# Building one-hot rows token by token in the expert-gate stage of a decoder layer

## The chip, the core and the metric

The kernel runs as one program on one core of a Trainium2 chip. The metric is device time in microseconds (us) of that core. Engines are named as in the profile: PE (TensorE), PEld (its weight load), DVE (VectorE), ACT (ScalarE), POOL (GpSimd), SP (the queue that issues most of the loads).

## The reference, cut to what matters

One layer of a hybrid decoder runs over 592 tokens; the last part, PEER, looks up experts. For each of 576 tokens there are 8 heads, and each head picks 16 of 128 × 128 experts by a first index (0 to 127), a second index (0 to 127) and a softmax gate:

```python
idx  = jnp.take_along_axis(cidx, pos, axis=-1)       # first index * 128 + second index
gate = jax.nn.softmax(sv, axis=-1)
act  = gelu(einsum('nd,nhkd->nhk', hb, u[idx]))
out  = einsum('nhk,nhkd->nd', gate * act, v[idx])
```

The kernel computes the activation of every expert for every token, so it needs the gates as a dense matrix: for one token a 128 × 128 table with the gate at (second index, first index) of each of its 128 picks, and zero elsewhere. The change is in how these tables are made.

## The kernel before

Everything is written out by hand, engine by engine, with semaphores; no scheduler reorders anything. PE runs products over 352 weight tiles of 128 columns (line 392): each is 48 matmuls of 288 columns, since both operands are split into a high and a low part in fp32r and three of the four cross products are summed. POOL splits each weight tile first: `w_hi` (line 365), then `w_lo` (line 368). It may start on tile n when PE has finished tile n-2.

The tiles of `peer_u` come in three parts: 52 plain ones, then 72 tiles that carry the gate work, then 4 plain ones. In each of the 72 tiles PE inserts two **quads** (at k = 2 and k = 6 of 8 steps). A quad serves 4 tokens; there are 144 quads. For one token PE multiplies a one-hot matrix by a gated one-hot matrix (line 624): `oh2` holds, for each of the token's 128 picks (on partitions), a one-hot row of the second index; `oh1` holds a one-hot row of the first index times the gate, once with the gate's high part and once with its low part, 256 columns in all. The result lies in PSUM as a high and a low table and has to be added up.

For a quad the work around PE is:

- DVE `one_hots` (lines 1426 to 1438): one compare for `oh2`, one compare for `row1`, and one multiply of `row1` by the high gates into `oh1`, each over 4 × 128 columns.
- ACT `gated` (line 911): `row1` times the low gate into the other half of `oh1`, one instruction for each token.
- ACT `gates_out` (line 921): the low table out of PSUM into the staging buffer `gst`, laid out (expert, token), so that neighbours of a row lie 64 bytes apart.
- DVE `gather_gates` (lines 1445 and 1448): the first 8 experts of the sum into `c_gate`, then the whole sum, `gst` plus the high table in PSUM, back into `gst`. Its end (`bank_read`) lets PE write the same PSUM banks again, two quads later.

DVE makes the one-hot rows 3 quads ahead, in a ring of 4 buffers. Its program order in the loop is: gather quad n, one-hots of quad n+3, gather quad n+1, and so on. ACT also takes the gelu of each tile out of PSUM (line 887) and sends `gst` to memory after every 4 quads (line 931).

Of the kernel before, what the change touches and what calls it, by code (L numbers as in the profile page):

```python
# [99 lines left out]
def build(nc, xT, trunk, up, down, cols, masks, ident, reset, segmask, iota, wgl, wg, gates, keys, conv0, h0,  # L100
# [99 lines left out]
    row1 = [at(f"row1{i}", [P, QT, NK], F32, s3 + 45568 + 2048 * i) for i in range(RING)]  # L200
    gst = [at(f"gst{i}", [P, NK, GB], F32, s3 + 24576 + 8192 * i) for i in range(2)]
    g_hi = at("g_hi", [P, TO], F32R, s3 + 40960)
# [69 lines left out]
    def c_(name, k=0):  # L272
# [42 lines left out]
    gparts_done, oh_done, ohg_done, g_mm, g_part, g_first = (  # L315
        sem(n) for n in ("gparts_done", "oh_done", "ohg_done", "g_mm", "g_part", "g_first"))
# [7 lines left out]
    with blk as b:  # L324
# [54 lines left out]
        def _(pe):  # L379
# [277 lines left out]
        def _(act):  # L657
# [286 lines left out]
            act.wait_ge(gparts_done, 2)  # L944
            for q in range(AHEAD - 1):
                gated(q, q)
            up_tiles(i0, i0 + LOOP2 - 1, gates_out, store_gates)
            up_tiles(i0 + LOOP2 - 1, i0 + LOOP2, lambda j, i: gates_out(j, i + (LOOP2 - 1), False),
                     lambda j, i: store_gates(j, i + (LOOP2 - 1)))
# [36 lines left out]
        def _(dve):  # L986
# [470 lines left out]
            for q in range(AHEAD):  # L1457
                one_hots(q, q, wait=False)
# [125 lines left out]
```

## Time and profile before

| | |
|---|---|
| median of 3 runs | 2764.07 us (2762.41 to 2767.46) |
| span of the profiled execution, first to last instruction | 2764.7 us |
| PE / DVE / POOL / ACT busy, share of the span | 92% / 64% / 48% / 28% |
| stage with the gate quads (72 tiles) | from about 1251 us to about 1908 us |

The profiled execution's own time is its span of 2764.7 us; no other time of it is given, and it lies among the three runs. The chain that ended last runs over PE for 64% and over DVE for 18%, so for most of the span PE sets the pace, and there is a part where DVE does. Busy shares are means over the whole span, so the stage has to be read by itself.

### The profile page before, as it was taken

What the parts mean: (1) busy time and instruction counts of PE and PEld (TensorE: products, weight loads), DVE (VectorE), ACT (ScalarE), POOL (GpSimd) and SP (SyncE); (2) the same over time, 40 slices, a digit from 0 to 9 for tenths busy, and PEclk for the clock granted to TensorE, in tenths of its full rate; (3) what the DMA queues carried; (4) which work ended last, traced back from release to release, by engine and by line L of the source; (5) the groups of instructions that cost most, each with busy time, mean ns of one, the idle gap of its engine ahead of it and who ended that gap; (6) DMA issues with size and microseconds to landing.
All of it is one profiled execution on the core that took longest, in us unless ns stands there. A gap on an engine that the chain in (4) does not pass through costs nothing.

```text
span 2764.7 us, 49075 instructions
## 1 busy us (share of the span) xinstructions
PE 2550.1 (92%) x18535; PEld 2487.8 (90%) x18535; DVE 1759.4 (64%) x2757; ACT 781.8 (28%) x1330; POOL 1323.2 (48%) x708
## 2 busy tenths in 40 slices
PE   6999999879989999998888888888999999999997
PEld 5999998769979999997877878788999999999997
DVE  6325425758652899948888888888455464464463
ACT  3113203641110111115665666664011010010111
POOL 3543412435544566663434343434555555555553
PEclk9999987989999999999999999999999999999998
DMA  3122232133212333334343434344945546546521
GB/s 128 62 76 75 99 118 96 70 131 111 99 54 70 113 127 130 123 131 146 142 155 147 149 136 152 149 150 153 294 149 185 183 152 201 171 152 211 160 79 62
DMA packets 179550, 365.45 MB, mean 132 GB/s; under 512 B 10384, under 2 KB 88848, under 8 KB 174624
## 3 DMA queue, kind: packets, MB, share of 16 engines
q1 hardware_dynamic: 52416, 189.36, 19.9%
q10 hardware_dynamic: 127072, 175.21, 18.7%
q8 instruction: 46, 0.75, 0.1%
q14 instruction: 16, 0.13, 0.0%
HBM read 274.72 MB, written 89.80 MB: 132 GB/s over the span
## 4 chain that ended last, share of the span: by engine, by line
PE 64%; DVE 18%; ACT 8%; issue 7%; ACTq 2%; DVEq 1%; POOL 0%; DMA 0%; POOLq 0%
PE ps L392 58%; DVE row L1431 5%; DVE oh L1431 4%; ACT gst L921 2%; ACT oh L911 2%; ACT ast L887 1%; PE ps L531 1%; PE ps L580 1%; ACTq L889 1%; PE ps L523 1%; ACT L887 1%; PE ps L476 1%; DVE c_gate L1445 1%; DVE gst L1448 1%; DVE rr L1237 1%
## 5 line engine op out<-in xcount | busy, mean ns | idle before, releaser
L365 POOL TENSOR_SCALAR w_hi<-w_raw 128x1024 fp32r<-128x1024 f32 x352 | 399.2, 1134 | 1385.0 <-issue 1034.6
L368 POOL TENSOR_TENSOR w_lo<-w_raw,w_hi 128x1024 fp32r<-128x1024 f32 x352 | 924.0, 2625 | 29.4
L392 PE MATMUL ps<-n_hi,w_hi 128*128 128x288 f32 x2048 | 437.3, 294 | 4.4 <-POOL w_lo L368 3.7
L392 PE MATMUL ps<-c_hi,w_hi 128*128 128x288 f32 x2048 | 438.8, 295 | 0.0
L392 PE MATMUL ps<-n_hi,w_lo 128*128 128x288 f32 x2048 | 437.3, 294 | 0.0
L392 PE MATMUL ps<-n_lo,w_hi 128*128 128x288 f32 x2048 | 436.7, 294 | 0.0
L392 PE MATMUL ps<-c_lo,w_hi 128*128 128x288 f32 x2048 | 435.7, 294 | 0.0
L392 PE MATMUL ps<-c_hi,w_lo 128*128 128x288 f32 x2048 | 434.9, 293 | 0.0
L1478 DVE TENSOR_TENSOR x<-x,ps 128x576 f32<-128x576 f32 x128 | 93.7, 750 | 411.2 <-PE ps L392 411.2
L392 PEld LDWEIGHTS ps<-n_hi,w_hi 128*128 128x128 f32 x2048 | 326.5, 188 | 6.0 <-POOL w_lo L368 4.9
L392 PEld LDWEIGHTS ps<-c_lo,w_hi 128*128 128x128 f32 x2048 | 329.6, 187 | 0.0
L392 PEld LDWEIGHTS ps<-n_lo,w_hi 128*128 128x128 f32 x2048 | 328.4, 188 | 0.0
L392 PEld LDWEIGHTS ps<-n_hi,w_lo 128*128 128x128 f32 x2048 | 328.1, 188 | 0.0
L392 PEld LDWEIGHTS ps<-c_hi,w_lo 128*128 128x128 f32 x2048 | 327.2, 188 | 0.0
L392 PEld LDWEIGHTS ps<-c_hi,w_hi 128*128 128x128 f32 x2048 | 327.0, 188 | 0.0
L961 ACT ACTIVATE c_hi<-c_act 128x576 fp32r<-128x576 f32 x128 | 87.9, 687 | 683.1 <-DVE c_act L1469 682.2
L392 PE MATMUL ps<-h_hi,w_hi 128*128 128x288 f32 (+1 forms) x1024 | 230.4, 307 | 20.7 <-ACT ga L836 18.2
L911 ACT ACTIVATE oh<-row,g_lo 128x128 fp32r<-128x128 f32 x576 | 182.0, 388 | 190.7 <-DVE row L1431 190.7
L392 PE MATMUL ps<-h_lo,w_hi 128*128 128x288 f32 (+1 forms) x1024 | 225.2, 302 | 0.0
L392 PE MATMUL ps<-h_hi,w_lo 128*128 128x288 f32 (+1 forms) x1024 | 223.5, 300 | 0.0
L624 PE MATMUL ps<-oh,oh 128*128 128x256 f32 x576 | 104.0, 303 | 102.7 <-DVE gst L1448 101.4
L392 PEld LDWEIGHTS ps<-h_hi,w_hi 128*128 128x128 f32 x1024 | 170.1, 195 | 27.2 <-ACT ga L836 20.6
(234 smaller groups left out, 3682.3 us busy)
## 6 DMA issues: line engine op xcount, KB each, us to landing
w_raw<-in_up SPq DMA_DIRECT2D x128, 512.0 KB, 3.2
w_raw<-in_down SPq DMA_DIRECT2D x128, 512.0 KB, 3.3
w_raw<-in_trunk SPq DMA_DIRECT2D x96, 512.0 KB, 3.2
act_scratch<-ast ACTq DMA_DIRECT2D x128, 288.0 KB, 2.1
c_act<-act_scratch ACTq DMA_DIRECT2D x16, 2304.0 KB, 10.0
gate_scratch<-gst ACTq DMA_DIRECT2D x36, 1024.0 KB, 4.0
c_gate<-gate_scratch ACTq DMA_DIRECT2D x15, 2304.0 KB, 18.8
sig_scratch<-stg ACTq DMA_DIRECT2D x24, 288.0 KB, 2.1
```

The source lines that it names most:

```text
L365: nc.gpsimd.tensor_scalar(w_hi[j % 2][:, :, :], w_raw[j][:, :, :], 1.0, 1.0, ALU.mult, ALU.mult).then_inc(w_hi_done, 1)
L368: nc.gpsimd.tensor_tensor(w_lo[j % 2][:, :, :], w_raw[j][:, :, :], f(w_hi[j % 2][:, :, :]), ALU.subtract).then_inc(w_split, 1)
L392: last = nc.tensor.matmul(ps[:, 2 * p + a, 0:w], wt[:, k, :], act[:, k, t0 + a * w:t0 + (a + 1) * w], start=k == 0 and part == 0, stop=k = ...
L476: last = nc.tensor.matmul(ps[0:w, 4 + turn % 4, h * P:h * P + w], z[:, zk, c * P:c * P + w], z[:, h, c * P:c * P + w], start=True, stop=True)
L523: last = nc.tensor.matmul(ps[:, 4, g * 64 + s * DEC:g * 64 + (s + 1) * DEC], st_s[s % SB][:, h, d * P:(d + 1) * P], qk[:, h, t0:t0 + DEC], ...
L624: last = nc.tensor.matmul(ps[:, 4 + 2 * (q % 2) + t // 2, (t % 2) * 2 * P:(t % 2 + 1) * 2 * P], oh2[q][:, t, :], oh1[q][:, t, :, :].rearra ...
L887: A(halves(ast[j][:, :]), opair(j % 2), ACT.Gelu).then_inc(pair_free[j % 2], 1)
L911: last = A(oh1[q][:, t, 1, :], row1[q][:, t, :], ACT.Copy, scale=g_lo[:, ds(n * QT + t, 1)])
L921: A(gates_, parts[:, :, 1, :], ACT.Copy).then_inc(g_part, 1)
L961: A(c_hi[gg][:, k, :], c_act[gg][:, k, :], ACT.Copy).then_inc(c_hi_done, 1)
L1431: last = V.tensor_tensor(buf[:, :, :], iot[:, :].unsqueeze(1).to_broadcast([P, QT, NK]), chT[:, side, ds(n * QT, QT)].unsqueeze(2).to_broa ...
L1478: V.tensor_tensor(halves(x[:, d, META:]), halves(x[:, d, META:]), opair(d % 4), ALU.add).then_inc(d_free[d % 4], 1)
```

## The change

DVE no longer compares and multiplies over 4 × 128 columns with tensor operands. For each token it issues three instructions of 128 columns with one tensor input (the row of numbers 0 to 127) and [128, 1] operands, one value for each partition: a compare for `oh2`, a fused compare-and-multiply by the high gate, and a fused compare-and-multiply by the low gate. `row1` goes, and with it ACT's four scalings for each quad. ACT copies the low table densely into a new buffer `g_part_lo` (two of them) and DVE adds both tables into `gst`, so `gst` is only written. The wait for the staging buffer's store (`g_stored`) moves from ACT to DVE. DVE's loop is unrolled over all 144 quads. The wait for the last gather stands ahead of the first `prepare` of the next stage.

```diff
             def gate_quad(q, n):
-                pe.wait_ge(oh_done, 2 * n + 2)
-                pe.wait_ge(ohg_done, n + 1)
+                pe.wait_ge(oh_done, n + 1)
                 pe.wait_ge(bank_read, n + (CT - 1))
...
-            def gates_out(j, i, more=True):
+            def low_parts(j, i):
                 for q in (2 * j, 2 * j + 1):
-                    if q % BQ == 0:
-                        act.wait_ge(g_stored[q // BQ], i * 16 + 16)
                     act.wait_ge(g_mm, i * 2 * BQ + (q + 1))
-                    gates_, parts = quad_views(q)
-                    A(gates_, parts[:, :, 1, :], ACT.Copy).then_inc(g_part, 1)
-                    if more or q + AHEAD - 1 < 2 * BQ:
-                        gated((q + AHEAD - 1) % RING, i * 2 * BQ + (q + AHEAD - 1))
+                    parts = quad_views(q)[1]
+                    A(g_part_lo[q % 2][:, :, :], parts[:, :, 1, :], ACT.Copy).then_inc(lo_out, 1)
...
-            def one_hots(q, n, wait=True):
-                if wait:
+            def one_hots(n):
+                q = n % RING
+                if n >= RING:
                     dve.wait_ge(g_mm, n - (RING - 1))
-                for buf, side in ((oh2[q], 1), (row1[q], 0)):
-                    last = V.tensor_tensor(buf[:, :, :], iot[:, :].unsqueeze(1).to_broadcast([P, QT, NK]),
-                                           chT[:, side, ds(n * QT, QT)].unsqueeze(2).to_broadcast([P, QT, NK]),
-                                           ALU.is_equal)
+                for t in range(QT):
+                    k = n * QT + t
+                    V.tensor_scalar(oh2[q][:, t, :], iot[:, :], chT[:, 1, k:k + 1], None, ALU.is_equal)
+                    V.tensor_scalar(oh1[q][:, t, 0, :], iot[:, :], chT[:, 0, k:k + 1], f(g_hi[:, k:k + 1]),
+                                    ALU.is_equal, ALU.mult)
+                    last = V.tensor_scalar(oh1[q][:, t, 1, :], iot[:, :], chT[:, 0, k:k + 1], g_lo[:, k:k + 1],
+                                           ALU.is_equal, ALU.mult)
                 last.then_inc(oh_done, 1)
-                dve.wait_ge(oh_done, 2 * n + 1)
-                V.tensor_tensor(oh1[q][:, :, 0, :], row1[q][:, :, :],
-                                f(g_hi[:, ds(n * QT, QT)]).unsqueeze(2).to_broadcast([P, QT, NK]), ALU.mult
-                                ).then_inc(oh_done, 1)
...
+            def gather_gates(n):
+                dve.wait_ge(lo_out, n + 1)
+                b, q = n // BQ, n % (2 * BQ)
+                if n % BQ == 0:
+                    dve.wait_ge(g_stored[b % 2], 16 * (b // 2 + 1))
                 gates_, parts = quad_views(q)
-                V.tensor_tensor(c_gate[0][...], gates_[:, :, 0:E1G], parts[:, :, 0, 0:E1G], ALU.add).then_inc(g_first, 1)
-                dve.wait_ge(g_first, n + 1)
-                V.tensor_tensor(gates_, gates_, parts[:, :, 0, :], ALU.add).then_inc(bank_read, 1)
+                V.tensor_tensor(c_gate[0][...], parts[:, :, 0, 0:E1G], g_part_lo[q % 2][:, :, 0:E1G], ALU.add)
+                V.tensor_tensor(gates_, parts[:, :, 0, :], g_part_lo[q % 2][:, :, :], ALU.add).then_inc(bank_read, 1)
...
+            for n in range(BQ * NGB):
+                gather_gates(n)
+                if n + AHEAD < BQ * NGB:
+                    one_hots(n + AHEAD)
```

On DVE, from one gather to the next in the last pass of the loop, before (`oh_119` is a buffer of `oh2`, `oh_123` one of `oh1`; `chT` holds the picks' indices and gates):

```order
L1445 TENSOR_TENSOR c_gate_157<-gst_128,ps 128x4x8 [waits g_part]
L1448 TENSOR_TENSOR gst_128<-gst_128,ps 128x4x128 [waits g_first]
L1431 TENSOR_TENSOR oh_119<-iot,chT 128x512 [waits g_mm]
L1431 TENSOR_TENSOR row_127<-iot,chT 128x512
L1436 TENSOR_TENSOR oh_123<-row_127,g_hi 128x4x128 [waits oh_done]
L1445 TENSOR_TENSOR c_gate_157<-gst_128,ps 128x4x8 [waits g_part]
```

and now, cut after the second of the four tokens (the same three rows come twice more before the next gather):

```order
L1431 TENSOR_TENSOR c_gate_155<-ps,g_part_lo_127 128x4x8 [waits lo_out]
L1433 TENSOR_TENSOR gst_124<-ps,g_part_lo_127 128x4x128
L1416 TENSOR_SCALAR oh_116<-iot,chT 128x128 [waits g_mm]
L1417 TENSOR_SCALAR oh_120<-iot,chT,g_hi 128x128
L1419 TENSOR_SCALAR oh_120<-iot,chT,g_lo 128x128
L1416 TENSOR_SCALAR oh_116<-iot,chT 128x128
L1417 TENSOR_SCALAR oh_120<-iot,chT,g_hi 128x128
L1419 TENSOR_SCALAR oh_120<-iot,chT,g_lo 128x128
```

The order of gather and one-hots stays; three instructions with two tensor inputs became twelve with one, and the gather waits for ACT's copy alone.

On ACT, around one tile's two quads, before, in the last pass of the loop (`ast` takes the gelu):

```order
L921 ACTIVATE gst_128<-ps 128x4x128 [waits g_mm]
L911 ACTIVATE oh_120<-row_124,g_lo 128x128 [waits oh_done]
L911 ACTIVATE oh_120<-row_124,g_lo 128x128 x3
L921 ACTIVATE gst_128<-ps 128x4x128 [waits g_mm]
L911 ACTIVATE oh_121<-row_125,g_lo 128x128 [waits oh_done]
L911 ACTIVATE oh_121<-row_125,g_lo 128x128 x3
L887 ACTIVATE ast_142<-ps 128x576 [waits a_stored1,tile_done]
```

and now, in the loop:

```order
L911 ACTIVATE g_part_lo_126<-ps 128x512 [waits g_mm]
L909 REGISTER_ALU
L911 ACTIVATE g_part_lo_127<-ps 128x512 [waits g_mm]
L884 REGISTER_ALU
L886 ACTIVATE ast_140<-ps 128x576 [waits a_stored1,tile_done]
```

Two copies and eight scalings for each tile became two copies; ACT no longer waits for DVE's one-hot rows.

## Rows read from the trace of the kernel before

**Rows 1.** Busy time by stretch: plain tiles, then gate tiles; the first line names columns.

```profile
core 0: us, PE busy (x) PEld busy (x) DVE busy (x) ACT busy (x) POOL busy (x), PEclk, DMA share, GB/s
905.00:1240.00 335.00, 331.26 (x2496) 329.92 (x2495) 285.60 (x1028) 49.91 (x64) 210.43 (x103) 1.00 0.36 125
...
1401.00:1474.00 73.00, 61.16 (x446) 58.40 (x446) 63.63 (x80) 43.98 (x92) 29.06 (x16) 1.00 0.39 147
```

**Rows 2.** Waits of PE and DVE, 1252 to 1910 us: total us, times, longest us.

```profile
PE ps L624 <- DVE gst L1448: 101.4, 86, 1.6
...
DVE c_gate L1445 <- ACT gst L921: 59.0, 52, 2.1
```

**Rows 3.** Timeline of DVE, one gate tile: start us, us, engine, line, instruction [idle before].

```profile
1896.29 1.03 DVE L1448 TENSOR_TENSOR gst<-gst,ps 128x512 f32<-128x512 f32 x1
1897.22 0.68 DVE L1431 TENSOR_TENSOR oh<-iot,chT 128x512 fp32r<-128x512 f32 x1
1897.82 0.69 DVE L1431 TENSOR_TENSOR row<-iot,chT 128x512 f32<-128x512 f32 x1
...
1899.34 0.21 DVE L1445 TENSOR_TENSOR c_gate<-gst,ps 128x32 f32<-128x32 f32 x1
1899.59 1.12 DVE L1448 TENSOR_TENSOR gst<-gst,ps 128x512 f32<-128x512 f32 x1
1900.62 0.88 DVE L1431 TENSOR_TENSOR oh<-iot,chT 128x512 fp32r<-128x512 f32 x1
1901.42 2.88 DVE L1431 TENSOR_TENSOR row<-iot,chT 128x512 f32<-128x512 f32 x1
...
1905.18 1.07 DVE L1448 TENSOR_TENSOR gst<-gst,ps 128x512 f32<-128x512 f32 x1
```

**Rows 4.** Timeline of PE, ACT and POOL in the same tile.

```profile
1897.38 0.74 PE L624 MATMUL ps<-oh,oh 128*128 128x256 f32 x4 [1.32 <-DVE gst L1448]
...
1898.22 1.09 ACT L921 ACTIVATE gst<-ps 128x512 f32<-128x512 f32 x1 [0.97 <-PE ps L624]
...
1899.90 1.06 POOL L365 TENSOR_SCALAR w_hi<-w_raw 128x1024 fp32r<-128x1024 f32 x1 [5.04 <-PE ps L392]
1901.04 2.71 POOL L368 TENSOR_TENSOR w_lo<-w_raw,w_hi 128x1024 fp32r<-128x1024 f32 x1
```

**Rows 5.** Timeline of DVE, instructions with a per-partition operand (`col`) in a row.

```profile
568.10 0.28 DVE L1197 SCALAR_TENSOR_TENSOR xpad<-xpad,col 128x64 f32<-128x64 f32 x1
568.29 0.77 DVE L1232 TENSOR_TENSOR ii<-ii,xpad 128x592 f32<-128x592 f32 x1
...
2755.99 5.92 DVE L1504 SCALAR_TENSOR_TENSOR yraw<-x,col,rstd 128x576 f32<-128x576 f32 x8
```

**Rows 6.** One-input instructions on DVE: line 1021 (ns min/median/max), one beside POOL.

```profile
L1021 DVE TENSOR_SCALAR hn_raw<-x,col x8: 520/523/2630, 5.1 to 23.8; 128x592 f32<-128x592 f32 x8
...
722.31 0.72 DVE L1315 TENSOR_SCALAR xg<-x,col 128x576 f32<-128x576 f32 x1
...
721.67 1.04 POOL L365 TENSOR_SCALAR w_hi<-w_raw 128x1024 fp32r<-128x1024 f32 x1 [2.45 <-issue]
```

**Rows 7.** Timeline of DVE and POOL: short instructions in a row when POOL comes.

```profile
239.04 0.42 DVE L1102 TENSOR_TENSOR zed<-zed,qk 128x256 f32<-128x256 f32 x1
239.38 1.26 DVE L1101 TENSOR_TENSOR zed<-zed,qk 128x256 f32<-128x256 f32 x1
...
239.15 1.21 POOL L365 TENSOR_SCALAR w_hi<-w_raw 128x1024 fp32r<-128x1024 f32 x1 [6.43 <-PE ps L392]
```

**Rows 8.** Lines by themselves: ns min/median/max, first and last start us.

```profile
L921 ACT ACTIVATE gst<-ps x144: 1012/1067/1100, 1257.9 to 1907.4; 128x512 f32<-128x512 f32 x144
...
L1448 DVE TENSOR_TENSOR gst<-gst,ps x144: 1009/1084/1141, 1259.3 to 1909.2; 128x512 f32<-128x512 f32 x144
...
L1478 DVE TENSOR_TENSOR x<-x,ps x128: 740/753/756, 1940.4 to 2746.4; 128x576 f32<-128x576 f32 x128
...
L961 ACT ACTIVATE c_hi<-c_act x128: 672/687/696, 1916.2 to 2689.1; 128x576 fp32r<-128x576 f32 x128
```

More of the change, by code:

```diff
@@ L199, in build @@
     oh1 = [at(f"oh1{i}", [P, QT, 2, NK], F32R, s3 + 8192 + 4096 * i) for i in range(RING)]
-    row1 = [at(f"row1{i}", [P, QT, NK], F32, s3 + 45568 + 2048 * i) for i in range(RING)]
     gst = [at(f"gst{i}", [P, NK, GB], F32, s3 + 24576 + 8192 * i) for i in range(2)]
+    g_part_lo = [at(f"g_part_lo{i}", [P, QT, NK], F32, s3 + 45568 + 2048 * i) for i in range(2)]
     g_hi = at("g_hi", [P, TO], F32R, s3 + 40960)
@@ L314, in build @@
     a_stored = [sem(f"a_stored{i}") for i in range(4)]
-    gparts_done, oh_done, ohg_done, g_mm, g_part, g_first = (
-        sem(n) for n in ("gparts_done", "oh_done", "ohg_done", "g_mm", "g_part", "g_first"))
+    gparts_done, oh_done, g_mm, lo_out = (
+        sem(n) for n in ("gparts_done", "oh_done", "g_mm", "lo_out"))
     g_stored = [sem(f"g_stored{i}") for i in range(2)]
@@ L943, in _ @@
             act.sem_inc(c_in[0], 16)
[L944 to L949, printed above, removed]
+            up_tiles(i0, i0 + LOOP2, low_parts, store_gates)
             def c_load(gg, g):
@@ L1440, in gather_gates @@
-            def gather_gates(q, n, blkno):
-                dve.wait_ge(g_part, n + 1)
-                gates_, parts = quad_views(q)
-                t0 = QT * (q % BQ)
-                V.tensor_tensor(c_gate[0][:, ds(blkno, 1), :, t0:t0 + QT].rearrange("p o e t -> p (o t) e"),
-                                gates_[:, :, 0:E1G], parts[:, :, 0, 0:E1G], ALU.add).then_inc(g_first, 1)
-                dve.wait_ge(g_first, n + 1)
-                V.tensor_tensor(gates_, gates_, parts[:, :, 0, :], ALU.add).then_inc(bank_read, 1)
@@ L1450, in gate_pass @@
-            def gate_pass(i, more):
-                for q in range(2 * BQ):
-                    gather_gates(q, i * 2 * BQ + q, i * 2 + q // BQ)
-                    if more or q + AHEAD < 2 * BQ:
-                        one_hots((q + AHEAD) % RING, i * 2 * BQ + (q + AHEAD))
-            for q in range(AHEAD):
-                one_hots(q, q, wait=False)
-            with dve.Fori(0, LOOP2 - 1) as i:
-                gate_pass(i, True)
-            gate_pass(LOOP2 - 1, False)
+                for t in range(QT):
[5 more added lines that the diff above has]
+                                           ALU.is_equal, ALU.mult)
@@ new lines, in one_hots @@
+                last.then_inc(oh_done, 1)
+            def gather_gates(n):
[3 more added lines that the diff above has]
+                    dve.wait_ge(g_stored[b % 2], 16 * (b // 2 + 1))
+                gates_, parts = quad_views(q)
+                t0 = QT * (n % BQ)
+                V.tensor_tensor(c_gate[0][:, b, :, t0:t0 + QT].rearrange("p e t -> p t e"),
+                                parts[:, :, 0, 0:E1G], g_part_lo[q % 2][:, :, 0:E1G], ALU.add)
+                V.tensor_tensor(gates_, parts[:, :, 0, :], g_part_lo[q % 2][:, :, :], ALU.add).then_inc(bank_read, 1)
@@ L1464, in prepare @@
+            dve.wait_ge(gparts_done, 2)
+            for n in range(AHEAD):
+                one_hots(n)
+            for n in range(BQ * NGB):
+                gather_gates(n)
+                if n + AHEAD < BQ * NGB:
+                    one_hots(n + AHEAD)
             def prepare(gg, g):
@@ L1484, in _ @@
                 dve.sem_inc(d_free[p], 1)
-            dve.wait_ge(bank_read, CT + BQ * NGB)
             for p in range(2, 4):
```

6 lines of the change are left out of this document (1 added, 5 removed).

## The prediction, made before the changed kernel ran

> **What bounds the kernel now.** I read the busy time by stretch first, then the waits of the gate stage, then one tile of it on all engines. In the plain tiles PE is never short of work: 52 tiles take 335 us, 6.44 us each. In the gate stage eight tiles take 73 us, 9.12 us each, and PE is busy for only 61 of the 73; the granted clock is 1.00 in both [rows 1]. A gate tile is a plain one plus two quads of four matmuls. A plain matmul of 288 columns costs 6.44 / 48 = 0.134 us, one of 256 then 0.12, a quad 0.48: PE alone would need about 7.4 us. Most of the missing 1.7 us are waits at the quads: 101 us in the stage, nearly all for DVE's last addition into `gst`; DVE itself waits 59 us for ACT's copy [rows 2]. So DVE's turn (gather, then one-hots, twice for each tile) sets the pace, and PE waits for it.
>
> One tile shows how. The first turn runs freely: gather until 1897.32, `oh` at 1897.22, `row` 0.60 later, next `c_gate` at 1899.34. The second doesn't: `row` takes 2.88 us where it took 0.69 before [rows 3]. In that time POOL splits a weight tile, and `w_lo` runs from 1901.04 to 1903.75; `row` ends 0.55 us behind it. The gather before it, which reads PSUM, ran under `w_hi` (1899.90 to 1900.96) undisturbed [rows 4]. So an SBUF instruction with two inputs waits until POOL's instruction is over, and one that takes an input from PSUM does not. POOL's start is tied to the cycle: PE's quad follows the gather's end (1897.38), its tile ends a quad and twelve matmuls later, some 2.1 us, and that frees POOL, 2.58 us after the gather's end.
>
> **The change part by part.** Without POOL a turn costs now: one-hots 2.1 us (1897.22 to 1899.34), `c_gate` 0.25 to `gst`, `gst` about 0.98 to the next (0.93 and 1.03) [rows 3]: 3.35 us. DVE's waiting for ACT, 59 us [rows 2] over 72 tiles, is 0.8. So POOL blocks DVE for 9.12 - 6.7 - 0.8 = 1.6 us of a tile now.
>
> *Removed.* The three wide instructions, 2.1 us of DVE for each quad, and four scalings on ACT.
>
> *Added.* Twelve instructions of 128 columns. No row shows one with the same shape, so I build the price. With two tensor inputs 256 columns take 0.42 us and 512 take 0.69 [rows 3, 7], so a column costs 1.05 ns. With one input it is less: line 1021 does 592 columns in 520 ns at its fastest, where 1.05 ns each would be 620 [rows 6]. I take half, as the row at 722.31 has it below (576 columns in 0.32): 128 columns are 0.067 us. On top comes the start of each. Eight instructions in a row with a per-partition operand, 576 columns each, stand (5.92 - 0.81) / 7 = 0.73 us apart [rows 5], which is 0.60 for columns and 0.13 for the start; two wide instructions without such an operand stand 0.60 apart for 512 columns [rows 3], a start of 0.07. And one with such an operand and only 64 columns lets the next begin after 0.19 [rows 5], which is 0.067 + 0.12. I take 0.195 us: 12 x 0.195 = 2.34 us for each quad. Bounds: 0.135 if the operand's fetch is hidden (start 0.07), and for the eight with two operands 0.255 if the second costs as much as the first; I take the value of the nearest rows.
>
> The Trainium skill, "VectorE: DVE Perf Modes", section on the TRN2 errata, gives 58 cycles plus columns over the mode's factor, and advises tiles of 512 elements or more since the fixed part is paid for each instruction. By its figures an instruction would be 122 cycles, an estimate of 0.127 us, and the sum would be about that of the low bound, 2748. Its advice speaks against twelve short instructions for three long ones; the rows above agree with the advice and not with the figure.
>
> *`gst`.* It is now written but not read. ACT, which only writes it, takes 1067 ns where a dense copy of 576 columns takes 687; DVE's addition takes 1084 where a dense one of 576 columns takes 753 [rows 8]. Since ACT pays for the scattered write alone, I leave DVE's at 0.98 us from start to start. Bound: dense, 0.61 us. `c_gate` stays 0.25.
>
> A free turn is then 2.34 + 0.25 + 0.98 = 3.57 us, 0.2 more than now; two are 7.14.
>
> *POOL.* Do the new instructions wait for it? The one-input instruction at 722.31 does: `w_hi` holds until 722.71 and it ends at 723.03, 0.32 after that, just its own columns [rows 6]. And short instructions in a row don't keep POOL out: `w_hi` comes at 239.15 during one of them, and the next takes 1.26 us instead of 0.42 [rows 7]. So POOL gets in at the next gap. The walk, from the end of a gather that PE waits for (t = 0, 1897.32 in the rows): one-hots from -0.10 to 2.24, `c_gate` 2.24, `gst` 2.49, next one-hots due at 3.47. `w_hi` comes at 2.58 and holds until 3.62, under the gather; the first short instruction waits 0.15. It fits into the gap before `w_lo`, which then holds for 2.33 (its 2.71 less the 0.38 it waited for `oh`) [rows 3, 4]. The other eleven wait for all of that. Blocked: 2.5 us. The tile: 7.14 + 2.5 = 9.64 us, against 9.12.
>
> *ACT.* Its copy is needed at t = 2.24. PE's quad starts at 0.06, ACT follows at 0.90 [rows 4] and takes about 0.6 (687 ns less 64 columns): 1.5. So DVE's 59 us of waiting go; but POOL's hold, some 3.4 us of each tile, has to fall somewhere, and what ran under these waits and now meets the one-hots is in the 2.5 us above. ACT's own relief is worth nothing, since nobody waits for ACT then.
>
> *The rest.* The wait for `g_stored`, now on DVE with the one-hots queued behind it, asks for the store of a buffer that was filled four quads, some 18 us, earlier: nothing, and if that store were late, its lateness. Unrolling can't gain a wait, since DVE's waits in the stage name ACT alone [rows 2]; a longer stream could only cost, and I take nothing. The later wait before `prepare` is for DVE's own last addition; four plain tiles of PE cover it. The PE floor of 7.4 stays out of reach.
>
> **Sum.** 72 tiles x (9.64 - 9.12) = +37 us; with the start and the last quads, where the one-hots run out early, I take +36. The profiled execution's span is 2764.7 us, within the runs (median 2764.07), so no correction: 2800 us.
>
> **The rivals.**
> 1. *The short instructions keep off POOL's port (faster).* If they run at one column per cycle they cost 0.195 + 0.067 = 0.262, and need not wait. A turn is 3.14 + 1.23 = 4.37, the tile 8.74: -28 us, 2737. It decides as soon as an unblocked instruction costs under (9.12 / 2 - 1.23) / 12 = 0.278. Against it: both one-input rows [rows 6]; for it: neither has 128 columns or an fp32r output. The Trainium skill, "SBUF — State Buffer", section "Who interferes with whom", says just this: a DVE instruction with at most one SBUF input outside the two-port modes does not contend with GpSimd, and one in such a mode does; the row at 722.31 agrees with the second half, and no row here shows the first.
> 2. *The operand's fetch is hidden, or POOL's hold falls under the gather more often (faster).* At 0.135 the one-hots end at 1.52, the gather at 2.75, `w_hi` blocks 0.87, `w_lo` 2.33: 2 x (1.62 + 1.23) + 3.2 = 8.9, -16 us, 2748. If instead the tile stays blocked for only 1.6 us, it is 8.74: 2737. For it: half of POOL's hold is hidden now. Against it: POOL's start hangs on the gather, as the walk has it, and it puts `w_lo` on the one-hots.
> 3. *The second operand costs as much as the first.* Eight more starts of 0.06: one-hots 2.82, and `w_hi` at 2.58 now falls into them (1.0), `w_lo` under the gather and 1.1 beyond: 2 x (2.82 + 1.23) + 2.1 = 10.2, +77 us, 2842.
> 4. *`gst` becomes dense in price.* A turn is 3.20, `w_hi` blocks 0.52: 6.4 + 2.85 = 9.25, +9 us, 2774. The change would then do for ACT what it says and nothing for the time.
>
> **How the numbers follow.** A measurement of this kernel can tell 0.2%, 5.5 us, from no change. The forecast (2780 to 2825) 0.43; rival 3 0.17; rival 4 0.10, of which half lies within 0.2%; rival 1 0.13; rival 2 0.13; rivals 1 and 4 together (2 x 4.0 = 8.0, 2685) 0.04. Faster 0.30, within 0.2% 0.09 (with a little from the forecast's lower edge), slower 0.61. The range reaches from rival 1 to a little above rival 3: 2736 to 2855. It leaves out rivals 1 and 4 together and the far ends, some 0.1 to 0.15.
>
> **What would show it.** In the new profile: the twelve lines at about 0.2 us from start to start (right), 0.135 (rival 2), 0.25 for two thirds of them (rival 3); one of them for each tile about 2.5 us long, ended with POOL's `w_lo` (right), or none longer than 0.3 (rival 1); `gst` at 1.0 to 1.1 us or 0.7; PE waiting once per tile for `gst`, some 2 us, where 86 waits add to 101 now; no wait of DVE for ACT. Wrong above all would be the start of an instruction with two operands, on which each 0.01 us is worth 24 x 0.01 x 72 = 17 us over twelve, and the place of POOL's hold in the cycle.

## The result, and the profile after

The changed kernel takes 2825.4 us (median of four runs, 2820.6 to 2830.0) where the kernel before takes 2763.7: a ratio of 1.0225, with an interval from 1.021 to 1.024. It is slower by 62 us. The forecast was 2800, in the range 2736 to 2855, with slower as the likeliest sign. The profiled execution is the slowest of the four (2830.0 us, with a span of 2828.2).

All of it comes from the gate stage. Its first gather starts at 1256 us, 3 us earlier than before, and the last addition into `gst` at 1969.4 us, where it was 1909.2 [rows 8]. From first to last gather that is 713 us where it was 650, or 9.9 us for each of the 72 tiles where it was 9.0. Two stretches of the changed kernel, the whole stage and the eight tiles' length that [rows 1] shows, with the same columns:

```profile
1256.00:1969.40 713.40, 588.21 (x3976) 563.51 (x3974) 712.38 (x1980) 172.47 (x248) 252.47 (x142) 0.93 0.36 133
1401.00:1474.00 73.00, 59.08 (x408) 56.23 (x406) 72.94 (x209) 17.15 (x24) 25.23 (x15) 0.95 0.36 129
```

DVE (third sum) is now busy without a gap, 72.94 of 73 us where it was 63.63; ACT fell from 43.98 to 17.15. And the granted TensorE clock, 1.00 in the same stage before, is 0.93 to 0.95. The waits from 1252 to 1972 us, in the order of [rows 2]:

```profile
PE ps L623 <- DVE gst L1433: 124.3, 71, 2.1
...
DVE c_gate L1431 <- ACT g_part_lo L911: 0.5, 1, 0.5
```

DVE's 59 us of waiting for ACT are gone, as the change meant. PE's 71 waits, one for each tile, add to 124 us and are up to 2.1 us long; before, 86 waits added to 101 and none was over 1.6. The chain that ended last goes through DVE for 31% of the span (18% before), and the new lines head it:

```profile
PE ps L392 57%; DVE oh L1417 8%; DVE oh L1419 6%; DVE oh L1416 5%; DVE gst L1433 5%; PE ps L531 1%; PE ps L580 1%; PE ps L476 1%; PE ps L523 1%; DVE c_gate L1431 1%; DVE rstd L1230 1%; DVE rr L1220 1%; DVE rstd L1219 0%; DVE h_lo L996 0%; ACT L745 0%
```

The lines by themselves (ns min/median/max, first and last start), against [rows 8]:

```profile
L1416 DVE TENSOR_SCALAR oh<-iot,chT x576: 251/274/2447, 1247.6 to 1966.1; 128x128 fp32r<-128x128 f32 x192
...
L1417 DVE TENSOR_SCALAR oh<-iot,chT,g_hi x576: 327/334/2576, 1247.8 to 1966.3; 128x128 fp32r<-128x128 f32 x192
...
L1433 DVE TENSOR_TENSOR gst<-ps,g_part_lo x144: 992/1024/1080, 1256.2 to 1969.4; 128x512 f32<-128x512 f32 x144
...
L911 ACT ACTIVATE g_part_lo<-ps x144: 589/598/602, 1251.4 to 1968.7; 128x512 f32<-128x512 f32 x144
```

One tile on DVE (start, us, engine, line), from the gather that PE waits for to the next such gather:

```profile
1514.16 0.20 DVE L1431 TENSOR_TENSOR c_gate<-ps,g_part_lo 128x32 f32<-128x32 f32 x1
1514.26 1.00 DVE L1433 TENSOR_TENSOR gst<-ps,g_part_lo 128x512 f32<-128x512 f32 x1
1515.11 0.26 DVE L1416 TENSOR_SCALAR oh<-iot,chT 128x128 fp32r<-128x128 f32 x1
1515.29 0.34 DVE L1417 TENSOR_SCALAR oh<-iot,chT,g_hi 128x128 fp32r<-128x128 f32 x1
1515.55 0.34 DVE L1419 TENSOR_SCALAR oh<-iot,chT,g_lo 128x128 fp32r<-128x128 f32 x1
1515.80 0.28 DVE L1416 TENSOR_SCALAR oh<-iot,chT 128x128 fp32r<-128x128 f32 x1
...
1517.93 0.21 DVE L1431 TENSOR_TENSOR c_gate<-ps,g_part_lo 128x32 f32<-128x32 f32 x1
1518.03 1.06 DVE L1433 TENSOR_TENSOR gst<-ps,g_part_lo 128x512 f32<-128x512 f32 x1
1518.93 0.27 DVE L1416 TENSOR_SCALAR oh<-iot,chT 128x128 fp32r<-128x128 f32 x1
1519.11 2.42 DVE L1417 TENSOR_SCALAR oh<-iot,chT,g_hi 128x128 fp32r<-128x128 f32 x1
1521.46 0.33 DVE L1419 TENSOR_SCALAR oh<-iot,chT,g_lo 128x128 fp32r<-128x128 f32 x1
...
1523.85 0.19 DVE L1431 TENSOR_TENSOR c_gate<-ps,g_part_lo 128x32 f32<-128x32 f32 x1
1523.95 0.99 DVE L1433 TENSOR_TENSOR gst<-ps,g_part_lo 128x512 f32<-128x512 f32 x1
```

and POOL, in that tile and the next:

```profile
1517.84 1.09 POOL L365 TENSOR_SCALAR w_hi<-w_raw 128x1024 fp32r<-128x1024 f32 x1 [5.36 <-PE ps L392]
1519.01 2.44 POOL L368 TENSOR_TENSOR w_lo<-w_raw,w_hi 128x1024 fp32r<-128x1024 f32 x1
1528.97 1.06 POOL L365 TENSOR_SCALAR w_hi<-w_raw 128x1024 fp32r<-128x1024 f32 x1 [7.51 <-issue]
```

The reader sees four prices here. A compare with one operand is followed by the next instruction after 0.18 to 0.20 us, a fused one with two after 0.25 or 0.26; a token costs 0.71 us, a quad 2.82. `c_gate` takes 0.10 and `gst` 0.85 to 0.90 to the next start. The turn without POOL is 3.77 us (`c_gate` 1514.16 to 1517.93). And the turn with POOL, 5.92 us, has one short instruction of 2.42 us that ends with `w_lo` at 1521.5. `w_hi` starts 2.58 us after the gather's end at 1515.26, and runs under the next gather.

PE over the same time: the quads that wait, and the pairs of matmuls behind them.

```profile
1515.31 0.74 PE L623 MATMUL ps<-oh,oh 128*128 128x256 f32 x4 [1.61 <-DVE gst L1433]
1515.89 0.42 PE L392 MATMUL ps<-n_hi,w_hi 128*128 128x288 f32 x2
...
1524.99 0.91 PE L623 MATMUL ps<-oh,oh 128*128 128x256 f32 x4 [1.93 <-DVE gst L1433]
1525.70 0.68 PE L392 MATMUL ps<-n_hi,w_hi 128*128 128x288 f32 x2
1526.18 0.68 PE L392 MATMUL ps<-n_lo,w_hi 128*128 128x288 f32 x2
...
1528.96 0.43 PE L392 MATMUL ps<-n_lo,w_hi 128*128 128x288 f32 x2
1529.22 0.43 PE L392 MATMUL ps<-n_hi,w_lo 128*128 128x288 f32 x2
```

with busy time and granted clock of these two pieces (the number behind POOL's):

```profile
1515.30:1517.90 2.60, 2.59 (x20) 2.59 (x21) 2.60 (x12) 1.31 (x3) 0.06 (x1) 1.00 0.69 285
1525.00:1529.00 4.00, 4.00 (x19) 4.00 (x20) 4.00 (x16) 0.78 (x2) 0.03 (x1) 0.57 0.00 0
```

After a wait of 1.61 us PE went on at its higher level, 2.4 GHz. After one of 1.93 us it ran at the lower, 1.2 GHz: pairs of matmuls stand 0.48 us apart instead of 0.26, until about 1529. The tile then ends later, and POOL's `w_hi` starts 4.0 us after the gather's end (1524.94) instead of 2.6. Its hold no longer falls under the gather but on the rows behind it. The intervals between one `c_gate` and the next show two kinds of blocked turn: 42 of 5.9 to 6.0 us, and 29 of 6.5 to 6.9, all but the first of these behind a fall of the clock.

The two waits shown don't tell by their length what the clock will do. Of PE's 43 waits of 1.88 to 2.06 us, 29 were followed by the lower level and 14 were not. The 28 waits of 1.1 to 1.6 us, after which it never came, each stand behind a tile that was already slowed, as the one of 1.61 does.

### The profile page after: what moved, and what is told of

The parts are those of the page before. It is cut to its first block, busy times and chain, and to the rows that moved or that the text cites. A ratio compares the mean times of both kernels' runs of the same rounds, so it can differ in the third digit from the quotient of the medians.

```text
span 2828.2 us, 48280 instructions
## 1 busy us (share of the span) xinstructions
PE 2588.1 (92%) x18535; PEld 2526.7 (89%) x18535; DVE 1902.2 (67%) x4053; ACT 559.3 (20%) x756; POOL 1313.8 (46%) x708
## 4 chain that ended last, share of the span: by engine, by line
PE 63%; DVE 31%; ACT 3%; issue 2%; ACTq 1%; POOL 0%; DMA 0%; SPq 0%; DVEq 0%; POOLq 0%
PE ps L392 57%; DVE oh L1417 8%; DVE oh L1419 6%; DVE oh L1416 5%; DVE gst L1433 5%; PE ps L531 1%; PE ps L580 1%; PE ps L476 1%; PE ps L523 1%; DVE c_gate L1431 1%; DVE rstd L1230 1%; DVE rr L1220 1%; DVE rstd L1219 0%; DVE h_lo L996 0%; ACT L745 0%
## 5 line engine op out<-in xcount | busy, mean ns | idle before, releaser
L365 POOL TENSOR_SCALAR w_hi<-w_raw 128x1024 fp32r<-128x1024 f32 x352 | 405.2, 1151 | 1457.6 <-issue 1108.8
L368 POOL TENSOR_TENSOR w_lo<-w_raw,w_hi 128x1024 fp32r<-128x1024 f32 x352 | 908.6, 2581 | 29.4
L392 PE MATMUL ps<-n_hi,w_hi 128*128 128x288 f32 x2048 | 453.3, 303 | 4.5 <-POOL w_lo L368 3.8
L392 PE MATMUL ps<-n_lo,w_hi 128*128 128x288 f32 x2048 | 452.3, 303 | 0.0
L392 PE MATMUL ps<-n_hi,w_lo 128*128 128x288 f32 x2048 | 452.0, 303 | 0.0
L392 PEld LDWEIGHTS ps<-n_hi,w_hi 128*128 128x128 f32 x2048 | 343.6, 197 | 6.0 <-POOL w_lo L368 4.9
L392 PEld LDWEIGHTS ps<-n_hi,w_lo 128*128 128x128 f32 x2048 | 343.4, 196 | 0.0
L392 PEld LDWEIGHTS ps<-n_lo,w_hi 128*128 128x128 f32 x2048 | 343.4, 196 | 0.0
L1417 DVE TENSOR_SCALAR oh<-iot,chT,g_hi 128x128 fp32r<-128x128 f32 x576 | 285.4, 496 | 0.0
L1419 DVE TENSOR_SCALAR oh<-iot,chT,g_lo 128x128 fp32r<-128x128 f32 x576 | 219.8, 382 | 0.0
```

The lines of the kernel that those rows point to most:

```text
L365: nc.gpsimd.tensor_scalar(w_hi[j % 2][:, :, :], w_raw[j][:, :, :], 1.0, 1.0, ALU.mult, ALU.mult).then_inc(w_hi_done, 1)
L368: nc.gpsimd.tensor_tensor(w_lo[j % 2][:, :, :], w_raw[j][:, :, :], f(w_hi[j % 2][:, :, :]), ALU.subtract).then_inc(w_split, 1)
L392: last = nc.tensor.matmul(ps[:, 2 * p + a, 0:w], wt[:, k, :], act[:, k, t0 + a * w:t0 + (a + 1) * w], start=k == 0 and part == 0, stop=k = ...
L1417: V.tensor_scalar(oh1[q][:, t, 0, :], iot[:, :], chT[:, 0, k:k + 1], f(g_hi[:, k:k + 1]), ALU.is_equal, ALU.mult)
L1419: last = V.tensor_scalar(oh1[q][:, t, 1, :], iot[:, :], chT[:, 0, k:k + 1], g_lo[:, k:k + 1], ALU.is_equal, ALU.mult)
```

## The experiments

Two theories stood at the start. The first: a tile is one loop through four engines. From the end of the gather that PE waits for, a quad, twelve matmuls and POOL's two instructions take a fixed time; DVE's rows that are left then follow, and then the next gather. So the second operand's price counts mainly where it stands behind POOL's hold, and PE's lower clock lengthens the fixed part. The rival: DVE is full, so its work simply adds up, wherever it stands, and the clock doesn't matter since PE waits anyway.

### What the second operand costs, and where

Both fused instructions of a token without their multiply:

```diff
-                    V.tensor_scalar(oh1[q][:, t, 0, :], iot[:, :], chT[:, 0, k:k + 1], f(g_hi[:, k:k + 1]),
-                                    ALU.is_equal, ALU.mult)
-                    last = V.tensor_scalar(oh1[q][:, t, 1, :], iot[:, :], chT[:, 0, k:k + 1], g_lo[:, k:k + 1],
-                                           ALU.is_equal, ALU.mult)
+                    V.tensor_scalar(oh1[q][:, t, 0, :], iot[:, :], chT[:, 0, k:k + 1], None, ALU.is_equal)
+                    last = V.tensor_scalar(oh1[q][:, t, 1, :], iot[:, :], chT[:, 0, k:k + 1], None, ALU.is_equal)
```

> The changed kernel with the two gate multiplies left out of its one-hot rows: all twelve instructions of a quad are compares with one per-partition operand. The gates are left out of the computation. Theory (the second operand is fetched at a price of its own, 0.06 to 0.07 us for each of eight instructions): the twelve go from about 2.84 us to 12 x 0.195 = 2.34 us, a free turn of DVE from 3.78 to about 3.3 us; a tile loses about 1 us plus what the lower clock of PE costs, so 70 to 95 us less than the changed kernel, 2730 to 2755 us, a little faster than before. Rival (the loss comes from the number of instructions, from code fetch of the unrolled stream or from POOL's port alone, not from what an instruction does): the two-operand lines were slow for other reasons, the time stays within 15 us of 2825.

It took 2760.7 us (2759.3 to 2764.1; ratio to before 0.9994, 0.9985 to 1.0004), 65 us under the changed kernel, and 6 above the top of the range that was expected. All twelve instructions then stand 0.195 us apart, the price that the forecast had taken. Turns are 3.29 and 5.73 us, and the clock in the stage is 1.00. The edit takes the multiply away together with its operand, so no run shows which of the two is paid for; "the second operand" means both here.

Then the same edit in the even quads alone, whose rows are made in the turn without POOL, and in the odd quads alone (`n % 2 == 1`), whose rows are made in the blocked one:

```diff
                     V.tensor_scalar(oh2[q][:, t, :], iot[:, :], chT[:, 1, k:k + 1], None, ALU.is_equal)
+                    if n % 2 == 0:
+                        V.tensor_scalar(oh1[q][:, t, 0, :], iot[:, :], chT[:, 0, k:k + 1], None, ALU.is_equal)
+                        last = V.tensor_scalar(oh1[q][:, t, 1, :], iot[:, :], chT[:, 0, k:k + 1], None, ALU.is_equal)
+                        continue
```

> The changed kernel, with the two gate multiplies left out of the one-hot rows of the even quads (those quads' gates are all ones, which leaves that part of the computation out): 8 of 12 short instructions take one operand there. These rows are written in the free turn, the one in which POOL doesn't hold DVE up; leaving the multiplies out of both turns gave 2760.7 against 2825. Theory (a tile is one loop: gather, quad, twelve matmuls, POOL's two instructions, the one-hots that are left, gather; time before POOL's start is not on it): the free turn becomes some 0.5 us shorter and the blocked one longer by most of that; 2805 to 2825. Rival (DVE's work simply adds up, whichever turn it is in): half of what both gave, 2785 to 2797.

> The same for the odd quads (their gates are all ones), whose rows are written in the blocked turn, behind POOL's hold. Theory: what stands behind POOL's hold counts in full, so most of what both gave: 8 x 0.065 x 72 = 37 us less than 2825, and more if PE keeps its clock: 2765 to 2790. Rival (DVE's work adds up): as in the even quads, 2785 to 2797.

Even: 2808.0 us (2807.5 to 2810.9), 17 less than the changed kernel. Odd: 2775.7 us (2774.6 to 2776.5), 50 less. The same instructions are worth three times as much behind POOL's hold, so the rival falls: DVE's work doesn't simply add up. The turns say why. In the odd case they are 3.78 and 5.50: the blocked turn lost 0.42 of the 0.52 that eight cheaper instructions save. In the even case the free turn is 3.29, 0.49 shorter, but the blocked one is 6.16 (median, from 5.9 to 6.9), since the gather comes earlier and more of POOL's hold falls behind it. The clock has its part too: it is 1.00 in the odd case and 0.94 in the even one. With the clock at 1.00 throughout, the comparison is between the odd case and the case with both: shortening the free turn by 0.49 there lengthens the blocked one by 0.23 (5.50 to 5.73). So about half of what is saved ahead of POOL's start comes back, not all of it, as the theory in its strict form had it.

### What the clock costs

Fourteen matmuls of 224 columns that add to nothing are put into PE's wait ahead of the second quad:

```diff
+                            if k == 6:
+                                for d in range(14):
+                                    nc.tensor.matmul(ps[:, 2 * (j % 2) + d % 2, HO:HO + 224], w_hi[j % 2][:, k, :],
+                                                     n_hi[:, k, 0:224], start=False, stop=False)
```

> The changed kernel with 14 matmuls of 224 columns into unused columns of PSUM added ahead of the second quad of each tile, where PE waits about 2 us for DVE. They add work for PE and nothing to the result. Theory (PE's granted clock falls to half after some of these waits, the tile then ends late, POOL starts late and its hold falls on the one-hots and not under the gather; about 31 of 71 tiles lose 0.75 us so): granted clock 1.00 in the stage, no blocked turn of DVE over about 6.1 us, 15 to 30 us less than the changed kernel, 2795 to 2810 us. Rival (the clock is only a sign that PE waits; DVE alone sets the pace): the time stays within 5 us of 2825 or rises with the added work.

PE works through most of its wait and has 0.41 us of it left:

```profile
1506.79 1.72 PE L640 MATMUL ps<-n_hi,w_hi 128*128 128x224 f32 x14
1508.92 0.74 PE L623 MATMUL ps<-oh,oh 128*128 128x256 f32 x4 [0.41 <-DVE gst L1437]
...
1401.00:1474.00 73.00, 69.45 (x521) 66.65 (x521) 72.93 (x213) 18.88 (x27) 26.32 (x16) 1.00 0.37 137
```

It took 2808.4 us (2807.3 to 2809.6), 17 us less than the changed kernel, with more work on PE. The granted clock is 1.00, and the turns of 6.5 to 6.9 us are gone but for the stage's first: 3.79 and 5.92, in each fourth tile 3.91 and 6.00. So 17 of the 62 us are the clock's, and the way goes through POOL: PE itself waits at each tile. Where PE's waits, but for the first of the stage, stayed at 1.56 us or less (the kernel before, and the runs with one operand in all quads and in the odd ones), the granted clock was 1.00 as well.

### The parts of the change alone

The kernel before with its DVE loop written out:

```diff
-            with dve.Fori(0, LOOP2 - 1) as i:
+            for i in range(LOOP2 - 1):
                 gate_pass(i, True)
```

> The kernel before with DVE's loop over the 144 quads written out, and nothing else. Theory (no wait for code stands in the rows of either kernel): within 0.3% of before, 2756 to 2772 us. Rival (the longer stream has to be fetched and costs on DVE, which sets the pace there): 10 us or more above before. Second rival (the register arithmetic of the loop held DVE up): 10 us or more below.

2756.6 us (2754.0 to 2761.1), a ratio of 0.998 (0.997 to 0.9989): 6 us faster.

The kernel before with ACT's dense copy and DVE's addition into `gst`; the wide rows and ACT's scalings stay:

```diff
-                    A(gates_, parts[:, :, 1, :], ACT.Copy).then_inc(g_part, 1)
+                    A(g_part_lo[q % 2][:, :, :], parts[:, :, 1, :], ACT.Copy).then_inc(g_part, 1)
...
-                                gates_[:, :, 0:E1G], parts[:, :, 0, 0:E1G], ALU.add).then_inc(g_first, 1)
-                dve.wait_ge(g_first, n + 1)
-                V.tensor_tensor(gates_, gates_, parts[:, :, 0, :], ALU.add).then_inc(bank_read, 1)
+                                parts[:, :, 0, 0:E1G], g_part_lo[q % 2][:, :, 0:E1G], ALU.add)
+                V.tensor_tensor(gates_, parts[:, :, 0, :], g_part_lo[q % 2][:, :, :], ALU.add).then_inc(bank_read, 1)
```

> The kernel before with the other half of the change alone: ACT copies the low table densely, DVE adds it to the high one straight into the staging buffer, the staging buffer's wait is on DVE. The wide one-hot instructions, ACT's scalings and the loop stay. Theory (this half is a gain: a gather costs 0.96 us in the changed kernel's rows where it took 1.23, and ACT's copy 0.60 where it took 1.07, on the chain from PE's quad to DVE's gather): a free turn of 3.35 us goes to about 3.1 and part of DVE's 59 us of waiting for ACT goes; 30 to 65 us less than before, 2700 to 2734 us. Rival (what stands between two gathers is POOL's hold, and time saved in a gather is only waited out behind it): within 10 us of 2764.

2746.4 us (2745.7 to 2747.4), 16 less than before, and so a miss: half of the least that was expected, and more than the rival allowed. The waits from 1256 to 1960 us show what is left:

```profile
PE ps L625 <- DVE gst L1448: 86.7, 86, 1.3
DVE c_gate L1446 <- ACT g_part_lo L920: 44.6, 33, 1.9
```

DVE's waiting for ACT went down from 59 to 45 us and PE's for DVE from 101 to 87. What is left of DVE's waiting starts at a place that neither the change nor this edit touches: ACT's loop goes round once in four tiles, and there ACT stands idle for 1.60 us without a wait that the profile shows, loads its activation table for 1.28 us, and only then copies. In the kernel before:

```profile
1514.22 1.28 ACT L921 ACT_TABLE_LOAD   x1 [1.60 <-issue]
1515.51 1.08 ACT L921 ACTIVATE gst<-ps 128x512 f32<-128x512 f32 x1
...
1516.75 0.21 DVE L1445 TENSOR_TENSOR c_gate<-gst,ps 128x32 f32 x1 [2.04 <-ACT gst L921]
```

In each four tiles DVE waits 2.0 us there, 1.1 in the next tile and 0.4 in the one behind that, which makes up the 59 us; with the dense copy the three are 1.8, 0.9 and 0.1. One tile in four takes 11.1 us before the change and the others 8.3 to 8.7, so the 9.12 us of [rows 1] is a mean of unlike tiles. With the dense copy they are 10.7 and 8.1 to 8.7. The rest of what the shorter copy and the shorter gather save is not seen in the time. That it lies in the free turn, ahead of POOL's start, is what the even and odd quads suggest; for this kernel it was not shown. ACT's loop written out was not tried. Together, dense copy and written-out loop give 23 us (2739.4, below), so the short rows in place of the wide ones cost the change some 86 us.

### What is left without the rows

One of each twelve short instructions stays, after the first four quads:

```diff
+                    if n < RING:
+                        V.tensor_scalar(oh2[q][:, t, :], iot[:, :], chT[:, 1, k:k + 1], None, ALU.is_equal)
+                        V.tensor_scalar(oh1[q][:, t, 0, :], iot[:, :], chT[:, 0, k:k + 1], f(g_hi[:, k:k + 1]),
+                                        ALU.is_equal, ALU.mult)
+                    elif t < QT - 1:
+                        continue
```

> The changed kernel with only one of each twelve short instructions after the first four quads; the other rows keep what stands in their buffers, so that most of the one-hot rows are left out of the computation. It shows what is left of the stage without them. Theory: 6.05 us from a gather's end to the end of POOL's hold, hardly any one-hot rows behind it, 0.96 for the gather: 7.0, so PE's own 7.4 a tile sets the pace, 2640 to 2665, no waits of PE at quads. Rival (the short instructions are not what the tile waits for): over 2720.

2636.7 us (two runs, 2635.7 and 2637.8). PE is busy for all of the 73 us and DVE for 26.45 of them:

```profile
1401.00:1474.00 73.00, 73.00 (x565) 73.00 (x564) 26.45 (x60) 26.30 (x37) 35.36 (x20) 1.00 0.51 186
```

A tile is 7.26 us, PE's own. So the stage has some 125 us in it for the kernel before, and 189 for the changed one.

### Another order on DVE

If the gathers, which read PSUM, run under POOL's hold undisturbed, then two of them in a row should hide more of it. Two orders were tried, each with the short rows and with the wide ones. In the first, the pair is the second quad of a tile and the first of the next:

```diff
+            gather_gates(0)
+            one_hots(AHEAD)
+            for n in range(1, BQ * NGB, 2):
+                for m in (n, n + 1):
+                    if m < BQ * NGB:
+                        gather_gates(m)
+                for m in (n + AHEAD, n + 1 + AHEAD):
+                    if m < BQ * NGB:
+                        one_hots(m)
```

> The changed kernel with DVE's order altered: both gathers of two neighbouring quads in a row, then both quads' one-hot rows (24 short instructions in a row). Theory: the gathers read PSUM and run under POOL's hold, of which less then falls on the one-hots; the loop through POOL no longer has a quad's one-hots behind it that PE waits for: 8.8 to 9.4 us a tile, 2755 to 2795. Rival (POOL's hold costs DVE as much wherever it falls, or the second gather now comes too late for PE): 2815 to 2850.

> The kernel before, with three edits: ACT's dense copy and DVE's addition into the staging buffer (2746 by itself), DVE's loop written out (-6 by itself), and the altered order of two gathers in a row and then two quads' one-hot rows. The wide compares and the scalings on ACT stay. Theory: with most of POOL's hold under the gathers and the waits for ACT, DVE needs 2 x 3.1 us a tile and some 1 to 2 us of hold: 7.6 to 8.4 us a tile, 2655 to 2715. Rival (the order gives nothing, because ACT's scalings or the gathers come late): 2735 to 2770.

Short rows: 2929.9 us (2924.3 to 2930.9). Wide rows: 2819.2 us (2816.0 to 2831.4). Both lie above what either theory expected, by 80 and by 49 us over the rivals' upper ends. First the waits with short rows, then those with wide ones, both from 1256 to 1960 us (the stage with short rows lasts to 2071):

```profile
PE ps L623 <- DVE oh L1419: 138.9, 34, 4.9
```

```profile
DVE c_gate L1446 <- ACT g_part_lo L920: 147.9, 70, 3.6
...
PE ps L625 <- ACT oh L912: 85.4, 18, 4.9
```

The second gather of a pair needs a quad of the next tile, for which DVE stands idle up to 2.8 us with short rows and 3.6 with wide ones, and meanwhile makes no rows; PE then waits up to 4.9 us for rows, and the granted clock of the stage is 0.89 and 0.92. Only the hold had been reckoned, not these two distances.

In the second order, the pair is the two quads of one tile, whose tables are both out of PE when the tile ends, just as POOL starts. Rows are made four quads ahead instead of three; with wide rows ACT goes on scaling two quads ahead, as in the kernel before:

```diff
-AHEAD = 3
+AHEAD = 4
...
-            gather_n(0)
-            one_hots(AHEAD % RING, AHEAD)
-            for n in range(1, NQ, 2):
+            for n in range(0, NQ, 2):
...
-                    if more or q + AHEAD - 1 < 2 * BQ:
-                        gated((q + AHEAD - 1) % RING, i * 2 * BQ + (q + AHEAD - 1))
+                    if more or q + 2 < 2 * BQ:
+                        gated((q + 2) % RING, i * 2 * BQ + (q + 2))
```

> The wide one-hot rows with the dense copy, as in the run with gathers in pairs, but the two gathers in a row are those of one tile's two quads, both of whose tables are out of PE when the tile ends, and the rows are made four quads ahead; ACT's scalings run two quads ahead. Theory: what failed in the other pairing was latency (the second gather of a pair waited for a quad of the next tile, and the rows came too late for PE); here both gathers fall under POOL's hold, which starts when the tile ends, and DVE needs 2 x 1.0 us for them, 1.5 us more of hold, and 2 x 2.1 us for the rows: 7.7 a tile, PE 7.4: 7.5 to 8.2, 2650 to 2705. Rival (a pair of gathers in a row is bad in itself, since PE waits for the first of the next tile's quads): 2740 or more.

2635.9 us (2635.1 to 2639.2): a ratio to the kernel before of 0.954 (0.9524 to 0.9556), 127 us faster than it and 190 faster than the change, and a little under the expected range. It is the time of the run without rows; PE is busy all the time, at the higher clock:

```profile
1401.00:1474.00 73.00, 73.00 (x560) 72.70 (x559) 72.31 (x101) 49.26 (x116) 34.54 (x20) 1.00 0.51 184
```

One tile on DVE, and POOL beside it:

```profile
1525.44 0.21 DVE L1446 TENSOR_TENSOR c_gate<-ps,g_part_lo 128x32 f32<-128x32 f32 x1
1525.54 1.07 DVE L1448 TENSOR_TENSOR gst<-ps,g_part_lo 128x512 f32<-128x512 f32 x1
1526.45 0.21 DVE L1446 TENSOR_TENSOR c_gate<-ps,g_part_lo 128x32 f32<-128x32 f32 x1
1526.54 1.07 DVE L1448 TENSOR_TENSOR gst<-ps,g_part_lo 128x512 f32<-128x512 f32 x1
1527.44 2.21 DVE L1430 TENSOR_TENSOR oh<-iot,chT 128x512 fp32r<-128x512 f32 x1
1529.58 0.68 DVE L1430 TENSOR_TENSOR row<-iot,chT 128x512 f32<-128x512 f32 x1
...
1532.84 0.20 DVE L1446 TENSOR_TENSOR c_gate<-ps,g_part_lo 128x32 f32<-128x32 f32 x1
...
1525.56 1.06 POOL L366 TENSOR_SCALAR w_hi<-w_raw 128x1024 fp32r<-128x1024 f32 x1 [3.84 <-issue]
1526.70 2.41 POOL L369 TENSOR_TENSOR w_lo<-w_raw,w_hi 128x1024 fp32r<-128x1024 f32 x1
```

Both gathers run from 1525.44 to 1527.44 under a hold that lasts from 1525.56 to 1529.11; only the first row instruction pays for the rest of it, 2.21 us instead of 0.69. DVE goes round in 7.40 us in this tile and 7.26 in the mean, with hardly a gap, PE in 7.3.

To see what of this is the order, it was taken back, with the dense copy and the written-out loop left in:

> The fast kernel with both gathers of a tile in a row (2635.9), with its order of gathers and rows taken back to that of the kernel before: dense copy, DVE's loop written out, wide rows three quads ahead. Theory (the order brought the gain): dense copy alone 2746, the loop written out -6, so 2738 to 2748. Rival (dense copy and written-out loop together bring much of it): under 2710.

2739.4 us (2739.1 to 2744.7). So the order, together with rows made four quads ahead, brings 104 of the 127 us; the two were not tried apart.

The same order with the short rows:

> The changed kernel with the same order: the two gathers of one tile, then 24 short instructions, four quads ahead. Theory: 24 x 0.236 = 5.7 us, 3.45 of POOL's hold with both gathers under it, so 9.1 to 9.3 a tile against 9.9, 2765 to 2785; PE waits for the rows or the gathers once in each tile, so its clock may still fall. Against the run with wide rows this shows the price of the short instructions where POOL's hold and the gathers are out of the way: (5.7 - 4.2) x 72 = 105 us. Rival (the short rows' price lies in where POOL's hold falls, not in their own sum): within 40 us of the wide one.

2846.4 us (2845.2 to 2849.6), slower than the changed kernel itself, 61 us above the expected range, and far from the rival's as well. Rows of DVE beside POOL's next two starts, 1516.12 and 1523.39:

```profile
1515.84 0.21 DVE L1431 TENSOR_TENSOR c_gate<-ps,g_part_lo 128x32 f32<-128x32 f32 x1
...
1517.16 2.57 DVE L1417 TENSOR_SCALAR oh<-iot,chT,g_hi 128x128 fp32r<-128x128 f32 x1
...
1523.45 1.15 DVE L1416 TENSOR_SCALAR oh<-iot,chT 128x128 fp32r<-128x128 f32 x1
1524.51 2.51 DVE L1417 TENSOR_SCALAR oh<-iot,chT,g_hi 128x128 fp32r<-128x128 f32 x1
```

Rows and gathers alone need 2 x 2.84 + 2 x 0.96 = 7.6 us, more than PE's 7.3. So DVE is not back at its gathers each time that a tile ends. Of two holds in a row, one had only its `w_hi` under a gather and the other fell on the rows whole; in DVE's next round there was none. Two tiles take 20.6 us, and the granted clock of the stage is 0.90. With the wide rows DVE's work and the hold's remainder just fit PE's tile; with the short rows they don't, and the two kernels are 211 us apart. How much of that is the clock's was not tried.

## Why the prediction was right in sign and short in size

- **Twelve instructions, 2.34 us.** They cost 2.82. The step that was mis-sized is the one the prediction named as its weakest: the price of an instruction with two operands, which it took as that of one with one (0.195). The compare does cost 0.195, the fused ones 0.26, rival 3's price. The value of the nearest row, one operand, was chosen where the upper bound was true. With all twelve at 0.195 the kernel took 2760.7 us, so on its own price for the rows the forecast of 2800 was 39 us too high.
- **`c_gate` 0.25 and `gst` 0.98.** They take 0.10 and 0.86. `c_gate` had been costed with the old wait for `g_first` behind it (0.25 to `gst`), and the change takes that wait away; this was in the diff and not in the sum. `gst` alone went from 1084 to 1024 ns, so the scattered write does carry nearly all of its price, as forecast, and rival 4 falls. Together 0.27 us less for a quad.
- **POOL's hold, 2.5 us.** It falls where the walk put it: `w_hi` 2.58 us after the gather's end, under the next gather, `w_lo` on the second short instruction. It costs 2.1 (5.92 less 3.79), between the forecast and the 1.6 that rival 2 asked for; with rows at the forecast's price it costs 2.4 (5.73 less 3.29). Rival 1 falls: instructions with one tensor input do wait, 2.42 us in the tile shown. The Trainium skill, "SBUF — State Buffer", section "Who interferes with whom", counts this kind of instruction among those that can take the port that GpSimd also uses, and says that the later one then waits for all of the other; the row that ends with `w_lo` agrees.
- **The tile, 9.64 us.** At the higher clock throughout it is 9.76 (mean of three tiles of 9.71 and one of 9.91): two quads' rows +0.96, gathers -0.54, the hold -0.37, each fourth tile +0.05. The errors cancel to about 0.1, 8 us in all, and the run with PE kept busy stands at 2808.4 against the forecast 2800. That closeness is luck: two terms were too dear and one too cheap. Rival 3, at 2842, is nearer to the measured time; it had the right price for the rows but kept the old one for the gather, and put `w_hi` on the rows.
- **The clock.** The prediction read 1.00 in both stretches of [rows 1] and didn't ask what a longer wait of PE would do to it. That is the missing step, 17 us: waits of up to 2.1 us where the longest had been 1.6, then half speed behind 29 of them, a later POOL, and a hold that misses the gather.
- **ACT.** The dense copy takes 598 ns (forecast 0.6), and DVE's waiting for it is gone (0.5 us is left). ACT's table load ahead of the copy, once in four tiles, was not in the walk; with rows at the forecast's price DVE still waits 0.52 us there. That ACT's relief is worth nothing was not shown apart. The wait for `g_stored` doesn't show. The written-out loop, taken at nothing, gives 6 us in the kernel before.
- **The fixed part of an instruction.** Rival 2's 0.135 us falls with the 0.195 measured. The Trainium skill, "VectorE: DVE Perf Modes", section on the TRN2 errata, would have had an instruction at an estimated 0.127 us; the traces show 0.195 and 0.26, and they decide. Its advice against many short instructions agrees with the result.

What stays open: which of PE's longer waits lower its clock; whether the fixed price of a fused instruction is the operand's or the multiply's; half of the 0.2 us by which each fourth tile is longer, with or without PE kept busy (the other half, 0.1 in the free turn, is ACT's table load: that gather starts 0.03 us behind the end of ACT's copy); and whether rows built from numbers that lie in PSUM would run under POOL's hold, which wasn't tried, since no bank is free for them.

## What to carry to other kernels

Where a stage is a loop through several engines, cost an instruction by where it stands in the loop, not by its engine's busy time: here the same half microsecond a tile was worth 50 us behind POOL's hold and 17 ahead of it, the clock's part included. Before making work on the pacing engine shorter, look whether its steps that a neighbour can't block can be put under the neighbour's hold; the reordering, with its longer look-ahead, gave 104 us where the cheaper copy gave 16, and it did so only where DVE's whole round fitted PE's tile. Look at the tiles one by one before taking a mean: one in four was long here. Give each small operand its own price, and ask of each longer wait of PE what its clock does after it.

## What the runs showed of the chip

- A DVE instruction of 128 fp32 columns with one [128, 1] operand lets the next start after 0.195 us, a fused one with two after 0.26: the multiply with its operand costs 0.065 us.
- PE came back at half its clock after 29 of 43 single waits of 1.88 to 2.06 us; the granted clock of the 4 us behind one such wait is 0.57. The price was paid through another engine, POOL.
- Two instructions on DVE that don't depend on each other and carry no semaphore wait between them stand 0.10 us apart (`c_gate` to `gst`) where 0.25 was seen with the wait, and with `gst` as an input.
- ACT loaded its activation table, 1.28 us each time, twice in each pass of its loop over four tiles; before the change DVE waited 2.0 us behind one of the two.
